# A hybrid encoder layer: the front of the delta rule at the end of its own turn, its inverse levels spread, and a last level with 64 stationary columns

### Which function is being tuned?

```python
def gated_delta_rule_chunked(q, k, v, g, beta):
    ...
    decay = jnp.exp(jnp.where(causal, gcum[..., :, None] - gcum[..., None, :], -jnp.inf))
    k_beta = k * beta[..., None]
    a_mat = jnp.einsum('bnhid,bnhjd->bnhij', k_beta, k) * decay * strict
    eye = jnp.eye(CHUNK, dtype=f32)
    rhs = jnp.concatenate([v * beta[..., None], k_beta * jnp.exp(gcum)[..., None]], axis=-1)
    sol = lax.linalg.triangular_solve(eye + a_mat, rhs, left_side=True, lower=True,
                                      unit_diagonal=True)
    u, w = sol[..., :dv], sol[..., dv:]
    qk = jnp.einsum('bnhid,bnhjd->bnhij', q, k) * decay
    ...
    _, o = lax.scan(step, state0, xs)
```

### Which lines change?

- The stages that make `AT` (k to rows, KK, the key's squares and scale, the scaling and the packing of `AT` into `VU`) move from slots 0 to 3 of the next turn to slots 25 to 31 of the pair's own turn. The silu of q goes from slot 28 to slot 19, and that of k from 28 to 26, with their tanh on ScalarE at 18 and 25.
- QK stays at slot 0. KK no longer waits for the output of the pair before (`on`); QK waits for `ATc`.
- The causal mask is added on GpSimd instead of VectorE, and its exponential is taken at slot 12.
- The inverse levels have slots of their own (`LEVEL`): level 0 goes from slot 7 to slot 2, the last product from 20 to 16. The scan begins at slot 20 instead of 21, and the stages behind it move forward by one.
- The last level's two products use only the 64 stationary columns that matter and write only 64 partitions; its mask works on 64 partitions.
- Some semaphores are joined or split.

```diff
@@ -97,11 +97,18 @@
 
 
 FIRST = 32
+STAGE = {0: 0, 1: 1, 2: 2, 3: 3, 6: 4, 7: 5, 8: 6, 10: 8, 20: 18, 21: 19, 22: 20, 23: 21, 24: 22, 25: 23, 28: 26, 29: 27}
+LEVEL = {0: FIRST, 2: 5, 4: 7, 6: 9, 8: 11, 11: 13, 12: 14, 13: 15, 15: 16, 16: 17}
 
 
 def stage_at(k):
 
-    return k if k < 4 else k - 3 if k >= 19 else k - 2 if 6 <= k < 18 else FIRST if k == 5 else None
+    return STAGE.get(k)
+
+
+def level_at(k):
+
+    return LEVEL.get(k)
...
+            def causal(p):
+
+                pool.wait_ge(sem("G_in"), 32 * p + 32)
+                if p:
+                    pool.wait_ge(sem("ATc"), p)
+                    pool.wait_ge(sem("QKm"), p)
+                pool.tensor_tensor(Em[:], G[:], four(cst[:, C_CAUSAL:C_CAUSAL + P]), ALU.add).then_inc(sem("am"), 1)
+
             pool.wait_ge(sem("kS_zero"), 1)
             decay_in(0)
             unit_blocks(0)
+            causal(0)
             for p in range(PAIRS):
                 power_of("length", "k_eps", row[:, 1, :], row[:, 4, :], p)
                 if p + 1 < PAIRS:
+                    pool.wait_ge(sem("egb"), p + 1)
                     pool.wait_ge(sem("am"), p + 1)
-                    pool.wait_ge(sem("egb"), p + 1)
                     decay_in(p + 1)
+                    causal(p + 1)
                     unit_blocks(p + 1)
...
-            def kk_qk(p):
-                pe.wait_ge(sem("silk"), p + 1)
-                if not isinstance(p, int) or p:
-                    pe.wait_ge(sem("on"), p)
+            def kk(p):
+
                 for x in range(4):
                     c = slice((x % 2) * P, (x % 2) * P + P)
                     mm = pe.matmul(C[:, 0, x * P:x * P + P], ck[:, x // 2, c], ck[:, x // 2, c], start=True, stop=True)
                 mm.then_inc(sem("KK"), 1)
+
+            def qk(p):
                 pe.wait_ge(sem("silq"), p + 1)
 
-                pe.wait_ge(sem("am"), p + 1)
+                pe.wait_ge(sem("ATc"), p + 1)
                 for x in range(4):
                     c = slice((x % 2) * P, (x % 2) * P + P)
                     mm = pe.matmul(C[:, 1, x * P:x * P + P], ck[:, x // 2, c], cq[:, x // 2, c], start=True, stop=True)
                 mm.then_inc(sem("QKp"), 1)
 
             def k_to_rows(p):
+                pe.wait_ge(sem("silk"), p + 1)
...
                 if n == 0:
                     pe.wait_ge(sem("seed"), p + 1)
+                    pe.wait_ge(sem("beside"), p + 1)
...
                 for x in range(4):
-                    mm = pe.matmul(C[:, 2, x * CH:x * CH + CH], AT[:, x, :], Tm[:, x, 0:CH], start=True, stop=True)
+                    mm = pe.matmul(C[CH:P, 2, x * CH:x * CH + CH], AT[:, x, CH:P], Tm[:, x, 0:CH], start=True, stop=True)
...
                 for x in range(4):
-                    mm = pe.matmul(C[:, 1, x * CH:x * CH + CH], Yz[:, 1, x, :], Um[:, x, CH:P], start=True, stop=True)
+                    mm = pe.matmul(C[0:CH, 1, x * CH:x * CH + CH], Yz[:, 1, x, 0:CH], Um[:, x, CH:P], start=True, stop=True)
...
                 if k == 0:
-                    kk_qk(p)
-                elif k == 1:
-                    k_to_rows(p)
+                    qk(p)
                 elif k == 2:
                     v_to_rows(p)
                 elif k == 4:
                     q_to_rows(p)
-                elif k in (5, 7, 9, 11, 13, 15):
-                    inv_level(p, (k - 5) // 2)
-                elif k == 16:
-                    inv_last_y(p)
-                elif k == 17:
-                    inv_last_x(p)
...
+            def key_stage(k, i):
+
+                if k == 28:
+                    k_to_rows(i)
+                elif k == 29:
+                    kk(i)
...
                     cols_quarter(pos, k, k % 8, 2 * ((s + 1) % 2))
+                    key_stage(k, i)
                     if chain:
                         chain_stage(stage_at(k), i - 1, True)
+                        level_stage(level_at(k), i - 1)
                     att_stage(k - ATT_LAG, i, chain)
...
-                if k == 26:
-                    act.wait_ge(sem("conv0"), 2 * i + 2)
-                    act.activation(flat(Em[:]), flat(cq[:]), ACT.Tanh, scale=0.5).then_inc(sem("tanh"), 1)
-                elif k == 27:
-                    act.wait_ge(sem("conv1"), 2 * i + 2)
-                    act.activation(flat(AT[:]), flat(ck[:]), ACT.Tanh, scale=0.5).then_inc(sem("tanh"), 1)
-                elif k == 31:
+                if k == 12:
                     act.wait_ge(sem("am"), i + 1)
                     for x in range(4):
                         h, t = x // 2, x % 2
                         r = act.activation(Em[:, x, :], Em[:, x, :], ACT.Exp, bias=gneg[:, t, ds(h + 2 * i, 1)])
                     r.then_inc(sem("E"), 1)
+                elif k == 18:
+                    act.wait_ge(sem("conv0"), 2 * i + 2)
+                    act.activation(flat(tmp[:]), flat(cq[:]), ACT.Tanh, scale=0.5).then_inc(sem("tanh"), 1)
+                elif k == 25:
+                    act.wait_ge(sem("conv1"), 2 * i + 2)
+                    act.activation(flat(AT[:]), flat(ck[:]), ACT.Tanh, scale=0.5).then_inc(sem("tanh"), 1)
+                elif k == 29:
+                    act.wait_ge(sem("k_rows"), i + 1)
+                    for x in range(4):
+                        r = act.activation(w[:, x // 2, x % 2, :], C[:, 2, x * P:x * P + P], ACT.Square,
+                                           accum_out=row[:, 0, x:x + 1])
+                    r.then_inc(sem("k_sum"), 1)
+                elif k == 31:
+                    if isinstance(i, int):
+                        act.wait_ge(sem("y_zero"), 1)
+                    act.wait_ge(sem("ATc"), i + 1)
+                    for q in range(4):
+                        R = quadrant(q)
+                        r = act.activation(VU[R, 0], AT[R, :, R], ACT.Copy)
+                    r.then_inc(sem("packed"), 1)
+                    for q in range(0, 4, 2):
+                        r = act.activation(VU[quadrant(q), 1], AT[quadrant(q), :, quadrant(q + 1)], ACT.Copy, scale=-1.0)
+                    r.then_inc(sem("beside"), 1)
...
                     act.wait_ge(sem("o_prod"), nth("o_prod", c, p))
                     act.wait_ge(sem("silz"), p + 1)
+                    if not isinstance(p, int):
+                        act.wait_ge(sem("silq"), p + 2)
...
-                        if k == 31:
-                            act.wait_ge(sem("on"), i)
                     if k in (9, 17, 25):
                         pad_in(i, k // 8 - 1)
                     att_k(k - ATT_LAG, i)
                     qk_front(k, i)
                     if chain:
-                        inverse_k(stage_at(k), i - 1)
+                        inverse_k(level_at(k), i - 1)
+                if chain:
+                    act.wait_ge(sem("on"), i)
 
             mixer_turn(0, False)
...
-                if k in (27, 28):
-                    th, dst, name = ((Em, cq, "silq"), (AT, ck, "silk"))[k - 27]
-                    dve.wait_ge(sem("tanh"), nth("tanh", k - 27, i))
+                if k in (19, 26):
+                    n = (19, 26).index(k)
+                    th, dst, name = ((tmp, cq, "silq"), (AT, ck, "silk"))[n]
+                    dve.wait_ge(sem("tanh"), nth("tanh", n, i))
                     dve.scalar_tensor_tensor(flat(dst[:]), flat(th[:]), 1.0, flat(dst[:]), ALU.add,
                                              ALU.mult).then_inc(sem(name), 1)
-                elif k == 29:
-                    dve.wait_ge(sem("G_in"), 32 * i + 32)
-                    dve.wait_ge(sem("silq"), i + 1)
-                    dve.tensor_tensor(Em[:], G[:], four(cst[:, C_CAUSAL:C_CAUSAL + P]), ALU.add).then_inc(sem("am"), 1)
+                elif k == 30:
+                    dve.wait_ge(sem("k_sum"), i + 1)
+                    dve.tensor_scalar(row[:, 1, :], row[:, 0, :], 4 * L2_EPS, None, ALU.add).then_inc(sem("k_eps"), 1)
+                    dve.wait_ge(sem("k_eps"), i + 1)
+                    dve.reciprocal(row[:, 3, :], row[:, 1, :]).then_inc(sem("k_inv"), 1)
+                    dve.wait_ge(sem("k_inv"), i + 1)
+                    dve.tensor_tensor(by_head(row[:, 2, :]), per_pair(beta, i), by_head(row[:, 3, :]),
+                                      ALU.mult).then_inc(sem("b_scale"), 1)
+                elif k == 31:
+                    dve.wait_ge(sem("KK"), i + 1)
+                    dve.wait_ge(sem("E"), i + 1)
+                    dve.wait_ge(sem("b_scale"), i + 1)
+                    for x in range(4):
+                        a = dve.scalar_tensor_tensor(out=AT[:, x, :], in0=C[:, 0, P * x:P * x + P], scalar=row[:, 2, x:x + 1],
+                                                     in1=Em[:, x, :], op0=ALU.mult, op1=ALU.mult)
+                    a.then_inc(sem("ATc"), 1)
+                    dve.tensor_tensor(kd[:], C[:, 2, :].rearrange("p (h t c) -> p h t c", h=2, t=TT)[:, :, 0, :],
+                                      each(kdecs[:, 0, ds(2 * i, 2)], 2), ALU.mult).then_inc(sem("kdec"), 1)
```

(54 more changed lines are left out.)

### Where does the old version spend its time?

The page is one execution under the profiler, slowest core; times in us unless marked ns, Lnnn a source line. Parts: engine busy times, 40 slices in busy tenths (PEclk is TensorE's granted clock), DMA queues, the critical chain, the costliest instruction groups (busy, mean ns, idle before and its releaser), DMA issues.

```text
span 1930.9 us, 27778 instructions
## 1 busy us (share of the span) xinstructions
PE 1908.9 (99%) x9545; PEld 1607.1 (83%) x9545; DVE 1273.1 (66%) x2261; ACT 1023.4 (53%) x2068; POOL 49.6 (3%) x80
## 2 busy tenths in 40 slices
PE   9999999999999999999999999999999999999997
PEld 7888888888888888888888788888888888888886
DVE  6658888888888756565665786555555555555555
ACT  4446665666566655455444554545444444444443
POOL 1000000000000000000000000000000000000000
PEclk9999999999999999999999999999999999999999
DMA  8666555455535557566566456555565565655552
GB/s 315 207 159 190 135 136 136 132 129 132 145 117 129 181 173 245 195 202 202 189 236 206 153 198 197 194 192 182 191 196 185 186 195 181 226 202 196 196 194 89
DMA packets 204178, 349.62 MB, mean 181 GB/s; under 512 B 6768, under 2 KB 73024, under 8 KB 203088
## 3 DMA queue, kind: packets, MB, share of 16 engines
q1 hardware_dynamic: 200704, 334.00, 52.6%
q0 software_dynamic: 3264, 14.47, 4.7%
q10 hardware_dynamic: 144, 0.26, 0.0%
HBM read 344.32 MB, written 2.10 MB: 179 GB/s over the span
## 4 chain that ended last, share of the span: by engine, by line
PE 89%; DVE 5%; issue 2%; ACT 2%; DMA 1%; DVEq 0%; ACTq 0%; POOL 0%; SPq 0%; POOLq 0%
PE dense L602 23%; PE dense L604 23%; PE dense L603 23%; PE dense L590 8%; PE dense L592 4%; PE chain L760 1%; DVE lo L1422 1%; DMA raw<-in_w_in_dram 1%; PE chain L842 1%; ACT hi L1077 1%; PE chain L1027 0%; PE chain L852 0%; PE chain L719 0%; PE chain L860 0%; DVE AT L1680 0%
## 5 line engine op out<-in xcount | busy, mean ns | idle before, releaser
L1422 DVE TENSOR_TENSOR lo<-raw,hi 128x512 fp32r<-128x512 f32 x1252 | 849.2, 690 | 518.9 <-ACT hi L1077 516.5
L1077 ACT ACTIVATE hi<-raw 128x512 fp32r<-128x512 f32 x1252 | 773.2, 630 | 620.2 <-PE dense L604 596.9
L602 PE MATMUL dense<-hi,xs 128*128 128x512 f32 x1376 | 539.7, 392 | 1.7 <-DVE xs L1970 1.1
L604 PE MATMUL dense<-lo,xs 128*128 128x512 f32 x1376 | 535.9, 389 | 0.0
L603 PE MATMUL dense<-hi,xs 128*128 128x512 f32 x1376 | 535.5, 389 | 0.0
L590 PE MATMUL dense<-xs,hi 128*128 128x512 f32 x1024 | 380.3, 410 | 1.0
L602 PEld LDWEIGHTS dense<-hi,xs 128*128 128x128 f32 x1376 | 258.4, 188 | 55.3 <-DVE xs L1970 2.0
L604 PEld LDWEIGHTS dense<-lo,xs 128*128 128x128 f32 x1376 | 258.3, 188 | 54.2
L603 PEld LDWEIGHTS dense<-hi,xs 128*128 128x128 f32 x1376 | 258.5, 188 | 52.4
L592 PE MATMUL dense<-xs,lo 128*128 128x256 f32 x1024 | 286.3, 280 | 0.0
L590 PEld LDWEIGHTS dense<-xs,hi 128*128 128x128 f32 x1024 | 192.6, 188 | 44.4 <-issue 5.2
(11 more groups left out here) (317 smaller groups left out, 1435.9 us busy)
## 6 DMA issues: line engine op xcount, KB each, us to landing
raw<-in_w_in_dram SPq DMA_DIRECT2D x115, 1024.0 KB, 5.1
raw<-in_w_ffn_gate_dram SPq DMA_DIRECT2D x44, 1024.0 KB, 5.0
raw<-in_w_ffn_up_dram SPq DMA_DIRECT2D x44, 1024.0 KB, 5.0
raw<-in_w_ffn_down_dram SPq DMA_DIRECT2D x44, 1024.0 KB, 5.0
raw<-in_w_br_att_dram SPq DMA_DIRECT2D x16, 1024.0 KB, 5.2
raw<-in_w_br_dn_dram SPq DMA_DIRECT2D x16, 1024.0 KB, 5.0
raw<-in_w_out_dram SPq DMA_DIRECT2D x16, 1024.0 KB, 5.1
raw<-in_w_ple_gate_dram SPq DMA_DIRECT2D x16, 1024.0 KB, 5.0
```

The costliest lines, as they stand in the source:

```text
L602: pe.matmul(o, ah, hi[:, s, :], start=(k == 0), stop=False)
L604: mm = pe.matmul(o, ah, lo[:, s, :], start=False, stop=(k == nk - 1))
L1077: act.activation(parts(pos, n)[0], raw[:, slot, off:off + 512], ACT.Copy).then_inc(sem("hi_ready"), 1)
L1422: dve.tensor_tensor(wl, raw[:, slot, off:off + 512], wh.bitcast(F32), ALU.subtract).then_inc(sem("lo_ready"), 1)
```

### How long did it take before?

| | |
|---|---|
| time, median of 3 runs | 1932.82 us (1932.26 to 1934.65) |
| the profiled execution | 1932.75 us, its span 1930.9 us |
| TensorE, products | 1908.9 us, 99% of the span |
| TensorE, weight loads | 1607.1 us, 83% |
| VectorE | 1273.1 us, 66% |
| ScalarE | 1023.4 us, 53% |
| GpSimd | 49.6 us, 3% |
| chain that ended last | TensorE 89%, VectorE 5%, issue 2%, ScalarE 2% |

### What was predicted before the run?

TensorE was taken as the bound, its products filling 99% of the span. From 1932.8 us, 6 for narrower products and 1.6 for waits gave 1925.2, forecast as 1925.5 us, between 1919.5 and 1933.

### Faster or slower?

Run time went up by 1.2%.

The changed kernel takes 1956.63 us (1956.33 to 1957.36) against 1932.93 us of the kernel before, timed beside it: a ratio of 1.0122, 95% interval 1.0104 to 1.0139. It is slower by 23.7 us (1.2%), outside the range and on the side that was not forecast.

A forecast was written before the change was run, and what follows sets the result against it.

The forecast's parts named there:

- What bounds the kernel: Whole kernel: TensorE's products fill 99% of the span, so only its work and its waits can change the time.
- The 64 columns: Last level's products: loading 64 stationary columns instead of 128 saves 54 ns a load, at most 6.9 us, 6 counted.
- The waits removed: TensorE's waits of 3.1 us before KK and 2.0 us before the first level go by the new order.
- The new waits of 0.5 us a turn, 3.5 us in all: Front at the turn's end: its chain of short steps makes new waits in seven turns, leaving 1.6 of 5.1 us won.
- VectorE and ScalarE are otherwise not on the path: Outside the front's chain, work on these two engines was claimed not to affect the time; no size given.
- The strongest way to the other side: Front: k's silu, `AT` and packing each over a microsecond late, 3.5 us in seven turns, giving 1946 us; slower had 0.13.

### Why was the prediction wrong?

**The main cause.** The loss of 23.7 us is 24.1 us of new waits of TensorE (29.2 us against 5.1) and about 1 us of one fall of its clock, less the 1.6 us of the narrower products. Of the 29.2 us, 18.0 stand around the attention's softmax, at slots 16 and 17, and 8.0 before the turn of v to rows. The cause of the greater part is the new slots of the inverse levels. With all inverse levels and the scan back in their old slots the kernel took 1943.7 us instead of 1956.6, and in the turns with a recurrence no wait for the probabilities was left.

The levels' new slots do their harm through the fixed order of ScalarE and VectorE. At the softmax, the transpositions and copies of the last levels stand before it, so the exponentials begin 12.6 us after the first scores instead of 10.2; with the last levels put back behind the softmax (and the scan in its old slots) they began 9.95 us after, the waits there fell from 18.0 to 9.9 us, and the time to 1952.1 us. The 9.9 us that remained show that level products also have a use there: three of them used to fill TensorE's time while the softmax ran on the others, in that kernel one was left, and TensorE reached the probabilities early and stood 1.38 us a turn. With all levels in their old slots that went as well. At v's silu, level 0's transposition and mask stand before it on VectorE: with the levels back the 8.0 us fell to 3.6. About 13 of the 23.7 us so belong to the new slots of the levels and the scan, and hardly to the scan's, since the waits that its old slots changed grew with them, by 7.2 us; the other part came with the new front, whose share is not separated cleanly.

**What bounds the kernel: right.** TensorE was taken as the bound and everything else as important only through its waits. This held: from kernel to kernel the length of a turn (65.1 us before, 66.5 to 68.4 in the kernels with the new front) followed TensorE's waits in it to within 0.5 us, apart from the falls of the clock.

**The 64 columns: right in the mechanism, too large in size.** 6 us were counted, from a load of 137 ns instead of 191; put alone on the kernel before, the narrower products gave 1.6 us (ratio 0.9991, 0.9982 to 1.0000). The load did get shorter by 54 ns. The term missed that the group then runs in another shape than its neighbours: it begins 0.21 us after the last dense record instead of 0.12, and from one dense stage to the next the saving is 0.11 us a group, 1.8 us in 16 groups. The trace before already showed the price at the attention's products of 64 columns, which begin 0.21 us behind the dense record. The Trainium skill says in TensorEngine Tiling (Array Packing), Key Properties, that changing the tiling mode drains TensorE; the 0.09 us more at the entry agrees with it, though the trace does not show a drain as such.

**The waits removed: right.** The 5.1 us before KK and the first level went.

**The new waits of 0.5 us a turn, 3.5 us in all: the step that failed.** They were 4.2 us a turn, 29.2 us in all. The estimate asked only whether the new front is ready in time for its own readers, and gave the second half of the change, the levels' slots, no price at all. "VectorE and ScalarE are otherwise not on the path" was said without a row to show it. Their busy shares of 66 and 53% seem to allow it; but in slots 9 to 17 a serial way leads through both of them, scores to probabilities, about 14 us long, and in the kernel before TensorE took the probabilities within 0.1 us of their being ready (344.69 and 344.75 us in one turn). There was no slack there to put anything in.

**The strongest way to the other side: right side, wrong places.** It said 1946 us, by k's silu, `AT` for QK and the packing for level 0 coming late by over a microsecond each. k's silu cost 0.9 us in all and QK nothing. The packing delayed v's silu rather than level 0: of the 8.0 us before v's turn 3.6 were left with level 0 in its old slot, and the rest was level 0 standing ahead of that silu on VectorE. Nothing of it was at the softmax, where the most was lost.

**Two explanations that fell.** ScalarE was not overfull before the softmax: with its 1.27 us exponential moved out of that stretch the time stayed (1956.5 us). Nor were the last two products too close together: three slots later they left 22.1 us of wait under the name of the probabilities, and the time was 1958.0 us.

**What stays open.** How much of the loss the new front makes by itself: with the levels and the scan back in their old slots, 11.3 us over the kernel before are left, of which 7.2 us of waits came with the scan running a slot later beside it. A kernel with the new front, the old levels and the scan in its new slots was not tried. Why the clock fell in some turns and not in others with the same waits is open too.

### What carries over to other kernels?

Where stages of several chains are interleaved in a fixed order on every engine, a stage moved forward costs whatever serial chain it now stands before, and a product moved to another slot of the bounding engine uncovers the latency that it had hidden: before moving one, mark for each slot which result the bounding engine reaches with no slack. Price every part of a diff, and the lightly loaded engines by the latency of the chains through them, not by busy share. A wait that only changes its name when its reader is moved tells that the producer is late.

### What did the runs show of the hardware?

- The granted clock of TensorE can take back part of what a removed wait gains. With v's turn and the first levels one slot later it fell to 0.50, the lower of the two levels (1.2 of 2.4 GHz), for about 3.4 us in five turns, each time behind stands of 1.56 to 1.61 and about 0.46 us, at 0.9 us a turn; in two other turns it stayed up behind 1.61 and 0.46 us. In the changed kernel, with stands of 1.67 to 1.75 and 0.46 us in every turn, it fell only once. The Trainium skill (TensorE: Matmul & The Clock Gate, What's actually happening) says that the clock follows how busy TensorE was recently and has these two levels; both traces agree with the levels, and they show no rule by which one kernel falls and the other does not.
- VectorE and GpSimd can lengthen each other's instructions. The causal mask on GpSimd took 1.3 us at the shortest and up to 1.75 us where a split of VectorE was already running. Where it began first, the split of VectorE took 1.77 us instead of 0.69, as in the kernel with the levels in their old slots (first line VectorE's, second GpSimd's):

```profile
333.01 1.77 DVE L1459 TENSOR_TENSOR lo<-raw,hi 128x512 fp32r<-128x512 f32 x1
```

```profile
332.75 1.48 POOL L551 TENSOR_TENSOR Em<-G,cst 128x512 f32<-128x512 f32 x1 [10.34 <-DMA G<-grow]
```

  So moving 0.68 us of work from VectorE to GpSimd cost VectorE 1.08 us there; in seven turns of the changed kernel the split beside the mask took 0.94 us, 0.25 more than alone. The Trainium skill (SBUF — State Buffer, SBUF: two separate sides) describes a pair of ports that the two share as an exclusive lock when VectorE's instruction has two SBUF inputs, as this one has; the two lines agree with it. What it did to the time was not measured by itself.
